# q, k and six retention outputs: transposes moved from TensorE to VectorE's 32x32 squares

**Trace summary.** How to read it: one execution, slowest core, us unless ns; L and a number is a source line. 1 busy time by engine, 2 the same in 40 slices (tenths; PEclk the granted TensorE clock), 3 DMA queues, 4 the chain that set the end, 5 groups by cost and what they waited for, 6 DMA issues and landing times.

```text
span 2318.8 us, 30592 instructions
## 1 busy us (share of the span) xinstructions
PE 2305.8 (99%) x10844; PEld 1923.5 (83%) x10844; DVE 1552.2 (67%) x2019; ACT 1260.1 (54%) x1710; POOL 48.7 (2%) x60
## 2 busy tenths in 40 slices
PE   9999999999999999999999999999999999999998
PEld 8788888888888888888888888888888888888886
DVE  6687576766777767678656666687656556456567
ACT  6444555777777777764454444465444444444443
POOL 1000000000000000000100000000000000000000
PEclk9999999999999999999999999999999999999999
DMA  9566546666666666666799659956655655665644
GB/s 316 154 181 212 166 153 187 193 192 195 195 190 193 196 191 191 196 187 186 219 168 184 177 179 170 186 181 183 196 174 176 196 175 171 200 183 165 197 161 175
DMA packets 220781, 434.03 MB, mean 187 GB/s; under 512 B 13456, under 2 KB 13744, under 8 KB 219904
## 3 DMA queue, kind: packets, MB, share of 16 engines
q1 hardware_dynamic: 218704, 422.50, 63.6%
q0 software_dynamic: 1536, 9.75, 1.1%
q10 hardware_dynamic: 432, 0.30, 0.0%
HBM read 430.30 MB, written 2.11 MB: 186 GB/s over the span
## 4 chain that ended last, share of the span: by engine, by line
PE 98%; issue 1%; DVE 1%; POOL 0%; DVEq 0%; ACT 0%; POOLq 0%
PE acc L558 89%; PE mix L558 7%; PE mix L653 0%; PE mix L731 0%; PE mix L1022 0%; PE mix L1048 0%; PE mix L747 0%; DVE res L2540 0%; DVEq L146 0%; DVE table L1998 0%; POOL rstd L497 0%; POOL arena L475 0%; DVE w_lo L1690 0%; DVE res L1712 0%; DVE res L2365 0%
## 5 line engine op out<-in xcount | busy, mean ns | idle before, releaser
L1690 DVE TENSOR_TENSOR w_lo<-raw,w_hi 128x1024 fp32r<-128x1024 f32 x787 | 958.9, 1222 | 560.0 <-ACT w_hi L1131 554.2
L558 PE MATMUL acc<-w_hi,x_both 128*128 128x512 f32 x3936 | 1247.9, 393 | 0.0
L1131 ACT ACTIVATE w_hi<-raw 128x1024 fp32r<-128x1024 f32 (+1 forms) x793 | 837.0, 1057 | 693.6 <-PE acc L558 636.3
L558 PEld LDWEIGHTS acc<-w_hi,x_both 128*128 128x128 f32 x3936 | 739.4, 188 | 152.0 <-DVE x_both L2377 0.3
L558 PE MATMUL acc<-w_lo,x_both 128*128 128x512 f32 x1968 | 767.0, 390 | 0.0
L558 PEld LDWEIGHTS acc<-w_lo,x_both 128*128 128x128 f32 x1968 | 370.1, 188 | 74.3
L558 PE MATMUL acc<-w_hi,y_hi 128*128 128x512 f32 x768 | 302.9, 394 | 0.0
L558 PE MATMUL acc<-w_hi,y_lo 128*128 128x512 f32 x768 | 299.6, 390 | 0.0
L558 PE MATMUL acc<-w_lo,y_hi 128*128 128x512 f32 x768 | 299.2, 390 | 0.0
L558 PE MATMUL acc<-x_both,w_hi 128*128 128x512 f32 (+2 forms) x640 | 210.3, 386 | 0.5 <-DVE z L2009 0.4
L558 PEld LDWEIGHTS acc<-w_hi,y_lo 128*128 128x128 f32 x768 | 144.2, 188 | 30.3
(11 more groups left out here) (233 smaller groups left out, 1264.4 us busy)
## 6 DMA issues: line engine op xcount, KB each, us to landing
raw<-in_ret_w_in SPq DMA_DIRECT2D x192, 512.0 KB, 4.1
raw<-in_w_up SPq DMA_DIRECT2D x176, 512.0 KB, 4.4
raw<-in_fox_w_in SPq DMA_DIRECT2D x128, 512.0 KB, 5.3
raw<-in_w_down SPq DMA_DIRECT2D x88, 512.0 KB, 4.1
raw<-in_w_in SPq DMA_DIRECT2D x78, 512.0 KB, 3.6
raw<-in_ret_w_out SPq DMA_DIRECT2D x64, 512.0 KB, 4.1
raw<-in_w_out SPq DMA_DIRECT2D x32, 512.0 KB, 3.7
raw<-in_fox_w_out SPq DMA_DIRECT2D x32, 512.0 KB, 4.0
```

The source lines that it names most:

```text
L558: return nc.tensor.matmul(o, l, r, start=start, stop=stop)
L1131: return nc.scalar.activation(o, i_, f, **kw)
L1690: V.tensor_tensor(lo, raw[:, g.base % RAW, :], hi, ALU.subtract).then_inc(lo_done, 1)
```

**Old kernel.**

| | before |
|---|---|
| median of 3 runs | 2320.84 us (2320.21 to 2321.2) |
| the profiled execution | 2321.05 us, its span 2318.8 us |
| TensorE matmul busy | 2305.8 us, 99% |
| TensorE weight load busy | 1923.5 us, 83% |
| VectorE busy | 1552.2 us, 67% |
| ScalarE busy | 1260.1 us, 54% |
| granted TensorE clock | 0.999 |

**Task.**

```python
def fox_branch(x, w_in, b_f, q_gain, k_gain, w_out):      # second layer
    q, k, v, gate, f_logit = split(x @ w_in)
    q, k = rms_norm(heads(q), q_gain), rms_norm(heads(k), k_gain)
    c = cumsum(log_sigmoid(f_logit + b_f))
    s = q @ k.T * 128 ** -0.5 + c[:, None] - c[None, :]
    o = softmax(where(causal, s, -inf)) @ v
    return (o * silu(gate)) @ w_out

def retention_branch(x, w_in, w_out):                     # third layer
    q, k, v, gate = split(x @ w_in)
    q, k = rotary(q), rotary(k) * 256 ** -0.5
    o = (q @ k.T * decay) @ v          # in chunks of 128 in the reference
    return (group_norm_heads(o) * silu(gate)) @ w_out
```

**Patch.** VectorE's transpose turns each 32x32 square of a tile in place of its grid (square row a, column b stays at a, b); 16 copies of 32 partitions then move the squares to (b, a). For the forgetting heads VectorE transposes the normed q and k of four heads at once (one instruction for each half of the tokens, 128x1024) into `spare`, ScalarE moves the 16 squares of q (with the product of both gains as its scale) and VectorE the 16 of k back into the buffer of `qk`. For retention it transposes q and k of two heads after the rotation into `rp`, and ScalarE moves all 16 squares (32x512). Outputs of the first six retention heads are transposed by VectorE (two of 128x512 for a head), moved by ScalarE in 16 copies of 32x256, and then split from SBUF; the last two heads keep TensorE's transposes of the output. The attention steps of the forgetting groups inside the next group's slots start one slot later. TensorE's transpose steps, and the copies of `qT` and `kT` out of PSUM in these layers, are gone. The first layer is as before.

```diff
+TURN_AT, RET_TURN_AT = 26, 29
+TURN_PER_SLOT = 3
+HEAD_LATE = 1
+Y_MOVE_AT, Y_PART_AT = 8, 14
...
+        qkT = qk[:].rearrange("p t h c -> p (t h c)").rearrange("p (g s) -> p g s", g=8)
+        def squares_of(buffer):
+            return buffer.rearrange("p (t g b c) -> p t g b c", t=TOK, g=8, b=P // QUAD)
+        fox_turned, ret_turned = squares_of(spare), squares_of(rp)
+        y_turned = z[:, 4:6, :, :].rearrange("p h t (k b c) -> p h t k b c", k=4, b=P // QUAD)
+        y_cols = heads[:].rearrange("p (k s) -> p k s", k=4)
+        def square(squares, k, g0, n):
+            b, a = k % 4, k // 4
+            out = qkT[QUAD * b:QUAD * (b + 1), g0:g0 + n, :].rearrange("p g (t a c) -> p t a g c", t=TOK, a=4)[:, :, a]
+            return out, squares[QUAD * a:QUAD * (a + 1), :, g0:g0 + n, b, :]
...
 TensorE
             def att_step(A, what, n, h, group, blk0):
                 if what == "T":
+                    if A is fox:
+                        return
...
                 elif what == "S":
-                    pe.wait_ge(A.qk_sb, n.at(1))
+                    if A is fox:
+                        pe.wait_ge(A.q_moved, group.at(1))
+                        pe.wait_ge(A.k_moved, group.at(1))
...
-            def ret_step(what, n, h, group, blk0):
-                if what == "T":
+            def ret_step(what, n, h, group, blk0, tail):
+                if what == "S":
                     if h == 0:
                         all_out(pe, blk0)
-                    pe.wait_ge(r_rot, group.at(1))
-                    if h > 0:
-                        pe.wait_ge(r_y, n.at())
-                    for a in range(2):
-                        for dt in range(2):
-                            for t in range(TOK):
-                                c = dt * S + t * P
-                                src = qk[:, t, 4 * a + 2 * h + dt, :]
-                                done = nc.tensor.transpose(M[a][:, c:c + P], src, ident[:])
-                    done.then_inc(r_qk_mm, 1)
-                elif what == "S":
-                    pe.wait_ge(r_qk_sb, n.at(1))
-                    if h > 0:
+                    pe.wait_ge(r_moved, group.at(1))
+                    if h > 0 and tail:
                         pe.wait_ge(r_lo, n.at())
...
-            RET_AT = {0: "T", 2: "S", 4: "O", 7: "Y"}
+                at, stride = ({2: "S", 4: "O", 7: "Y"}, RET_TAIL_STRIDE) if tail else ({2: "S", 4: "O"}, RET_STRIDE)
...
 ScalarE
+            def fox_move(group):
+                def step(s):
+                    for k in range((s - TURN_AT) * TURN_PER_SLOT, (s + 1 - TURN_AT) * TURN_PER_SLOT):
+                        if not 0 <= k < 16:
+                            continue
+                        if k == 0:
+                            act.wait_ge(fox.turned, group.at(1, TOK))
+                        out, src = square(fox_turned, k, 0, GROUP)
+                        a = k // 4
+                        done = a_(out, src, ACT.Copy,
+                                  scale=gains[QUAD * a:QUAD * (a + 1), G_FOX4 + k % 4:G_FOX4 + k % 4 + 1])
...
+            def ret_move(group):
+                def step(s):
+                    if RET_TURN_AT <= s < RET_TURN_AT + 8:
+                        for k in range(2 * (s - RET_TURN_AT), 2 * (s - RET_TURN_AT) + 2):
+                            if k == 0:
+                                act.wait_ge(r_turned, group.at(1, TOK))
+                            done = a_(*square(ret_turned, k, 0, 8), ACT.Copy)
...
+                    elif Y_MOVE_AT <= r < Y_PART_AT:
+                        for k in range(3 * (r - Y_MOVE_AT), min(3 * (r - Y_MOVE_AT) + 3, 16)):
+                            if k == 0:
+                                act.wait_ge(r_y_turned, m.at(1))
+                            a, b = k // 4, k % 4
+                            out = y_cols[QUAD * b:QUAD * (b + 1)].rearrange("p k (t a c) -> p t a k c", t=TOK, a=4)[:, :, a]
+                            done = a_(out, y_turned[QUAD * a:QUAD * (a + 1), h, :, :, b, :], ACT.Copy)
...
+                    elif r == Y_PART_AT:
+                        act.wait_ge(r_y_moved, m.at(1))
+                        a_(y_hi[:, 4 * h:4 * h + 4, :], y_cols, ACT.Copy, scale=0.5).then_inc(r_hi, 1)
...
 VectorE
+                    if A is fox:
+                        link(done)
+                        V.transpose(fox_turned[:, t].rearrange("p g b c -> p (g b c)"),
+                                    qk[:, t, :, :].rearrange("p h c -> p (h c)")).then_inc(fox.turned, 1)
...
+            def k_move(group):
+                def step(s):
+                    for k in range((s - TURN_AT) * TURN_PER_SLOT, (s + 1 - TURN_AT) * TURN_PER_SLOT):
...
+                        done = V.tensor_copy(*square(fox_turned, k, GROUP, GROUP))
...
+                    if s in (26, 28):
+                        t = (s - 26) // 2
+                        V.transpose(ret_turned[:, t].rearrange("p g b c -> p (g b c)"),
+                                    qk[:, t, :, :].rearrange("p h c -> p (h c)")).then_inc(r_turned, 1)
...
+                    elif r == 7 and not tail:
+                        v.wait_ge(r_y, m.at(1))
+                        for t in range(TOK):
+                            done = V.transpose(z[:, 4 + h, t, :], y_sb[:, t, :])
+                        done.then_inc(r_y_turned, 1)
+                    elif r == Y_PART_AT and not tail:
+                        v.wait_ge(r_hi, m.at(1))
+                        V.scalar_tensor_tensor(yl[:, 4 * h:4 * h + 4, :], y_cols, 0.5, yh[:, 4 * h:4 * h + 4, :],
+                                               ALU.mult, ALU.subtract).then_inc(r_lo, 1)
```

More of the change, by code:

```diff
@@ L254, in mixers_kernel @@
         G_FFN, G_POOL, G_Q, G_K, G_FQ, G_FK, G_LG, G_LB = 0, 16, 24, 25, 26, 27, 28, 44
-        VECTORS = 60
+        G_FOX4 = 60
+        VECTORS = 68
         raw_full = [sem(f"raw_full{k}") for k in range(RAW)]
@@ L300, in __init__ @@
                 self.masked, self.inverse = sem(p + "masked"), sem(p + "inverse")
-                self.qk_mm, self.qk_sb = sem(p + "qk_mm"), sem(p + "qk_sb")
+                if p == "fox_":
+                    self.turned, self.q_moved, self.k_moved = (sem(p + n) for n in ("turned", "q_moved", "k_moved"))
+                else:
+                    self.normed, self.qk_mm, self.qk_sb = (sem(p + n) for n in ("normed", "qk_mm", "qk_sb"))
                 self.biased = sem(p + "biased")
@@ L311, in mixers_kernel @@
         dec_full, ln_full = sem("dec_full"), sem("ln_full")
-        r_qk_mm, r_qk_sb, r_s_mm, r_st, r_o_mm = (sem("r_" + n) for n in ("qk_mm", "qk_sb", "s_mm", "st", "o_mm"))
+        r_turned, r_moved, r_s_mm, r_st, r_o_mm = (sem("r_" + n) for n in ("turned", "moved", "s_mm", "st", "o_mm"))
         r_v_lo, r_s_parts = sem("r_v_lo"), sem("r_s_parts")
         r_t, r_y, r_y_mm, r_hi, r_lo = (sem("r_" + n) for n in ("t", "y", "y_mm", "hi", "lo"))
+        r_y_turned, r_y_moved = sem("r_y_turned"), sem("r_y_moved")
         u_copied, u_turned, u_up, u_aff, u_c1, u_conv = ([sem(f"u_{n}{a}") for a in range(2)]
@@ L733, in att_step @@
                 elif what == "S":
-                    pe.wait_ge(A.qk_sb, n.at(1))
+                    if A is fox:
+                        pe.wait_ge(A.q_moved, group.at(1))
+                        pe.wait_ge(A.k_moved, group.at(1))
+                    else:
+                        pe.wait_ge(A.qk_sb, n.at(1))
+                    q, k = (qkT[:, h, :], qkT[:, GROUP + h, :]) if A is fox else (qT[:, 0, :], kT[:, 0, :])
                     if h > 0:
@@ L738, in att_step @@
                         o = M[1][:, t * P:(1 + 2 * t) * P]
-                        done = mm(o, qT[:, 0, t * P:(t + 1) * P], kT[:, 0, 0:(t + 1) * P], True, True)
+                        done = mm(o, q[:, t * P:(t + 1) * P], k[:, 0:(t + 1) * P], True, True)
                     done.then_inc(A.s_mm, 1)
@@ L759, in _, with att_slots @@
             ATT_AT = {0: "T", 1: "S", 3: "PT", 4: "V"}
-            def att_slots(A, n, group, blk0, stride=STRIDE):
+            def att_slots(A, n, group, blk0, stride=STRIDE, late=0):
                 def step(s):
                     for h in range(GROUP):
-                        if s - stride * h in ATT_AT:
-                            att_step(A, ATT_AT[s - stride * h], n.plus(h), h, group, blk0)
+                        if s - late - stride * h in ATT_AT:
+                            att_step(A, ATT_AT[s - late - stride * h], n.plus(h), h, group, blk0)
                 return step
@@ L994, in fox_group @@
                 n = Count(-4, 4, i)
-                step = att_slots(fox, n, Count(i - 1), blk)
+                step = att_slots(fox, n, Count(i - 1), blk, STRIDE, HEAD_LATE)
                 for b in range(3):
@@ L1007, in _ @@
                 fox_group(i)
-            def ret_step(what, n, h, group, blk0):
-                if what == "T":
+            def ret_step(what, n, h, group, blk0, tail):
+                if what == "S":
                     if h == 0:
```

(150 more changed lines are left out.)

1 line of the change is left out of this document (removed).

**After the run.** New time over old: 0.9938, so faster.

The changed kernel takes 2306.97 us (median of four runs, 2303.91 to 2307.22) against 2320.54 us for the kernel before (median of four runs, one more than above): the ratio is 0.9938, 95% interval 0.9924 to 0.9952, about 14 us less. Faster was forecast, with 2302 us; the time lies inside the range of 2297 to 2311, 5 us above the likeliest case. One of the four runs took 2303.91 us; what spared it 3 us is not known, so times alone do not settle differences of this size.

A forecast was written before the change was run, and what follows sets the result against it. The prediction took TensorE, busy 99% of the span, to bound the kernel; about 19.4 us of transposes removed, less a microsecond or so for small stalls, gave 2302 us, between 2297 and 2311.

The forecast's parts named there:

- 19.4 us of transposes saved: TensorE, both layers: 16 x 0.44 + 8 x 0.88 + 6 x 0.88 us of transposes removed, about 19.4 us.
- a microsecond or so for stalls: Whole kernel: allowance for small stalls, with weights split three chunks ahead expected to hold.
- eight transposes cost the stream 0.88 us: TensorE, retention heads: eight transposes start at 1702.87, the second matmul behind them at 1703.98, so they cost 0.88 us.
- four cost half of that, 0.44 us: TensorE, each of 16 forgetting heads: four transposes put at half of eight's cost, 0.44 us, an estimate.
- with weights split three chunks ahead that should hold: VectorE, last 14 slots of a group's 32 input chunks: about 38 us of work fits in 41 us.
- The rival that the prediction named: Forgetting groups: VectorE falls behind, TensorE waits about 6 us in each of four, about 2325 us; slower 0.05.
- its working for VectorE alone: Last 14 slots of a group's input: VectorE's splits, norm steps, transposes, copies, smaller pieces about 38 us against 41 us.
- priced a square at 0.42 us on both engines: Each forgetting group: 16 square copies on VectorE and 16 on ScalarE, about 0.42 us each.

**Why the prediction was right, and where its sum was off.**

The main cause of the gain: 176 transposes of 128x128 are gone from TensorE, which bounds the kernel at 99% busy before and after, and the stream of weight matmuls closes up. The kernel went from 2320.54 to 2306.97 us. The prediction summed 19.4 us of transposes saved and allowed a microsecond or so for stalls; the saving was there, and about 5.5 us of it were lost again in the forgetting layer.

- That eight transposes cost the stream 0.88 us was right. In the retention layer each of 14 sets of eight gives 0.89 us, 12.48 us by the starts of the same matmuls in both traces; with the retention part of the change alone the kernel took 2308.74 us. The added transposes and squares hold up nothing there.
- That four cost half of that, 0.44 us, was near enough. In a run where the forgetting layer's loads do not hold it up, its 16 sets of four give 7.5 us, 0.47 each.
- The step that failed is "with weights split three chunks ahead that should hold", with its allowance of a microsecond or so for small stalls. The forgetting layer gave 2.0 us of about 7.5. The prediction took the loads to have room throughout. But of the layer's four groups of heads, 0 to 3, groups 1 and 3 had the DMA engines full in the kernel before already (share 0.98 at 172 GB/s and 1.01 at 171 GB/s, against 0.59 at 177 GB/s in group 2). Faster matmuls there turned into later weights: ScalarE's wait for them rose from 10.8 to 67.5 us.
- The loss shows as waits of TensorE for PSUM banks. The largest stands where the gate's columns end the input of group 3: ScalarE must copy half of their sums out of the bank and VectorE add the rest before the output product can use it. ScalarE's copy came only at 1505.33, behind weight roundings and squares without a gap since 1497.40, and VectorE's last squares ended no earlier than the copy. TensorE waited 2.25 us, and with its clock then at the lower level (0.58 granted from 1507 to 1511 us) lost about 1.6 us more (the gain over the kernel before shrank from 1.69 to 0.12 us in eleven matmuls).
- The cause is shown from two sides. With half of the input loads of groups 1 to 3 left out the kernel took 2300.9 us; with groups 1 and 3 reading the columns of group 2, as many bytes and all squares in place, it took 2301.28 us. Both lie beside the 2302 us that were predicted, and in both TensorE no longer waits there.
- The rival that the prediction named was VectorE falling behind at the gate, with TensorE waiting about 6 us in each of the four groups. It had the place right, and the cause and the size wrong: the waits come in groups 1 and 3 only. With 15 of 16 squares of k left out on VectorE the time stayed at 2306.6 us. With those of q left out on ScalarE it was 2303.81 us, and VectorE became the last link; with both left out 2304.27 us. The squares help to place the wait, since both engines need idle time to catch up after late weights, but they make none where weights are in time. The prediction gave its working for VectorE alone and priced a square at 0.42 us on both engines; it measured 0.28 us there and 0.51 us on ScalarE, which had no idle time left at that place.
- That the time still lies inside the range owes something to luck: the range left room for 9 us of stalls above the likeliest case, and it held a stall of another cause than the one thought of.

What stays open is why columns 512 to 1023 and 1536 to 2047 of each of the four parts (q, k, v, gate) load slowly and 1024 to 1535 do not, and what share of the loss is the squares' own while weights are late.

**What to carry to other kernels.**

When TensorE bounds a kernel, look at every supply that it will draw on faster once work is taken from it, stretch by stretch: a DMA share that is 0.65 on average over the span hid two stretches at 1.0. Judge work moved to other engines by the time they need to catch up after a late transfer, and not by their mean load alone: here ScalarE was 59% busy over the span, yet at the place that mattered it won back 0.13 us in each round of 2.77 us. To place a gain, compare the starts of the same instruction in both traces: its steps show which layer pays and where the gain is given back.

**What was not expected of the hardware.**

- The same 512 KB loads take different DMA time by column alone: share 1.02 at 171 GB/s for group 3's own columns, 0.61 at 177 GB/s for those of group 2 in the same stretch.
- A square of 32x256 costs 506 ns on ScalarE with a scale from memory, 415 ns without, and 284 ns on VectorE. A VectorE transpose of 128x1024 takes 1245 ns; with its 32 square copies a group of four heads costs ScalarE and VectorE 16 x 0.506 + 16 x 0.284 + 2 x 1.245 = 15 us, to spare TensorE 4 x 0.47 = 1.9 us (ScalarE is also spared eight copies out of PSUM of 0.47 us). The Trainium skill ("VectorE: DVE Perf Modes", section "Rules for kernel authors") advises TensorE for a 128x128 transpose when PSUM will do as the target. This case differs: where TensorE bounds the kernel and the others idle, the detour won 0.89 us for each eight.
- TensorE's granted clock fell to the lower level after a wait of 2.25 us in the middle of dense work, and after one of 2.12 us in the run without k's squares; in the run without q's squares it did not fall after 1.1 us.
